# A plain fp32 first block, a new order of VectorE's steps, and Silu in one ScalarE function

### What is the reference?

```python
h = rmsnorm(x, norm_mix)
z = h @ w_in                            # qm, km, vm, om, gates (i, f), qd, kd, vd, gm, gd
qk = silu(causal_conv(concat([qm, km]), conv_w))
qm, km = qk[..., :512], qk[..., 512:]
# mLSTM: q scaled by 128 ** -0.5; scores (q . k) times the decay exp(dm - m_t), then times v
hm = sigmoid(om) * rmsnorm(mlstm(qm, km, vm, i, f), mlstm_gain)
...
# differential attention, branch products, w_out, cross attention,
# top 4 of 32 experts (clamped SwiGLU), final rmsnorm
```

### What was edited?

1. The first block (`qm`) is loaded in two halves straight into a slot of the ring and multiplied in plain fp32 with an unsplit `XF`; `xT` is multiplied by its gain on VectorE into `XF`, and the new step `halve` makes the high and low part of `XF` for the later blocks.
2. x is loaded, squared and normalised in two tiles of 128 tokens. The small inputs get semaphores of their own, and each reader waits for its own. TensorE's warming matmuls are 6 + 6 at the start, and the 8 after `xT` are gone.
3. The gate chain is a step of its own (`gate_chain`), and stands with `lambda` and `gates2` later in the list.
4. `qm` and `km` go through Silu on ScalarE straight into `QK`; the factor 128 ** -0.5 of the queries is put into the product of scores and decay.

```diff
-    normx split split vectors xT split split qm split split lambda gates km gates2 split split vm
-    mls split split vm mls split split om mlo mls mlo split split om mls mlo split split qd mlo
-    split split qd mlnorm split split kd hmT split split kd dfs split split dfa vd dft dfs dfa dfo
+    normx normx vectors xT halve wif split split qm gates split split split split km split split
+    vm lambda gate_chain split split vm om gates2 mls split split om mls mlo split split qd mls mlo
+    split split qd mls mlo split split kd mlo mlnorm split split kd hmT dfs split split dfa vd dft dfs dfa dfo
...
-    act.activation(work[:, i % 4, T:2 * T], work[:, i % 4, 0:T], ACT.Sigmoid).then_inc(conv_sig, 1)
+    done = act.activation(fm(QK)[:, i, :], work[:, i % 4, 0:T], ACT.Silu)
...
-    ins = dve.scalar_tensor_tensor(fm(QK)[:, chunk, :], work[:, chunk % 4, 0:T],
-                                   M_DK ** -0.5 if step == "qm" else 1.0,
-                                   work[:, chunk % 4, T:2 * T], ALU.mult, ALU.mult)
...
-    dve.tensor_tensor(d, A[k % 2][:, 0:3 * P], d, ALU.mult).then_inc(ml_probs, 1)
+    dve.scalar_tensor_tensor(d, A[k % 2][:, 0:3 * P], M_DK ** -0.5, d, ALU.mult,
+                             ALU.mult).then_inc(ml_probs, 1)
...
+    elif step == "halve":                                   # VectorE
+        for h in range(2):
+            cols = slice(h * D, (h + 1) * D)
+            dve.wait_ge(x_hi, h + 1)
+            dve.tensor_tensor(XT[1][:, cols], XF[:, cols], XT[0][:, cols].bitcast(f32),
+                              ALU.subtract).then_inc(x_halved, 1)
...
-            keep_warm(12)
-            pe.wait_ge(consts_done, CONSTS)
-            pe.wait_ge(small_in, 16 * N_SMALL)
+            keep_warm(6)
+            pe.wait_ge(consts_done, 2)
+            pe.wait_ge(gain_in, 16)
+            pe.transpose(A[3][:, 0:KC], vec_rows[0:KC, :], ident[0:KC, 0:KC]).then_inc(vec_ready, 1)
+            keep_warm(6)
...
+            def whole_block():
+                w = ring[:, FIRST, :].rearrange("p (k n) -> p k n", n=BLK)
+                for i in range(2):
+                    n = TILE["qm", 0] + i
+                    wait_evacuated(pe, n - 4)
+                    for j in range(2):
+                        c = (2 * i + j) * P
+                        for kk in range(KC):
+                            if i + j == 0 and kk % 2 == 0:
+                                wait_evacuated(pe, TILE["xT", 0] + kk // 2)
+                            if i + j == 0 and kk % 4 == 0:
+                                pe.wait_ge(first_in[kk // 4], 16)
+                            last = pe.matmul(bank[n % 4][:, j * T:(j + 1) * T], w[:, kk, c:c + P], fm(XF)[:, kk, :],
+                                             start=kk == 0, stop=kk == KC - 1)
+                    last.then_inc(tile_ready, 1)
```

More of the change, by code:

```diff
@@ L42 @@
 SLOTS = 10
+FIRST = 8
 EXPERT_BLOCKS = 6
@@ L74 @@
 EVACUATES = {
-    "xT": "dve", "qm": "dve", "km": "dve", "vm": "act", "om": "act", "qd": "act", "kd": "act", "vd": "act",
+    "xT": "dve", "qm": "act", "km": "act", "vm": "act", "om": "act", "qd": "act", "kd": "act", "vd": "act",
     "hmT": "dve", "memT": "dve", "kx": "act", "vx": "act", "gm": "act", "bm": "dve", "hdT": "dve",
@@ L183, in program @@
         RES, QK, VM, HM, OM, QD, KD, VD, GM = (mat[i] for i in (7, 2, 3, 8, 6, 4, 5, 9, 10))
+        XF = mat[8]
         XN, MEMN, HD, GD, KX, VX, NRM, QX = (mat[i] for i in (9, 2, 8, 6, 9, 6, 8, 10))
@@ L203, in program @@
         slot_no = sb("slot_no", [P, 2 * CAP])
-        head_row = QD[0:M_HEADS, 0:M_HEADS * P].rearrange("h (j p) -> h j p", p=P)
-        vec_rows = QD[0:NVEC, M_HEADS * P:(M_HEADS + 1) * P]
+        vec_rows = VM[0:NVEC, M_HEADS * P:(M_HEADS + 1) * P]
         vec = sb("vec", [P, NVEC])
@@ L221, in program @@
         stat = sb("stat", [P, 64])
-        gate = OM[0:M_HEADS, :].rearrange("h (j t) -> h j t", t=T)
+        gate = QD[0:M_HEADS, :].rearrange("h (j t) -> h j t", t=T)
         a_em = sb("a_em", [P, TT, 2 * M_HEADS])
@@ L227, in program @@
         work_t = sb("work_t", [P, BLK])
+        head_row = work_t[0:M_HEADS, :].rearrange("h (j p) -> h j p", p=P)
         X2T = work[:, :, :].rearrange("p a n -> p (a n)")
@@ L239, in program @@
         consts_done = sem("consts_done")
-        small_in = sem("small_in")
-        x_in, mem_in = sem("x_in"), sem("mem_in")
+        small_in, gain_in, vec_in, w_if_in = sem("small_in"), sem("gain_in"), sem("vec_in"), sem("w_if_in")
+        x_in, mem_in = [sem("x_in0"), sem("x_in1")], sem("mem_in")
         w_loaded = [sem(f"w_loaded{i}") for i in range(SLOTS)]
+        first_in = [sem("first_in0"), sem("first_in1")]
+        x_hi, x_halved = sem("x_hi"), sem("x_halved")
         w_used = sem("w_used")
@@ L282, in program @@
         out_ready, stored = sem("out_ready"), sem("stored")
-        N_SMALL, CONSTS = 14, 14
+        N_SMALL, CONSTS = 5, 14
         bias_in, bgu_in = sem("bias_in"), sem("bgu_in")
@@ L314, in program @@
         gbank, ubank, xbank, tbank = bank[4], bank[5], bank[6], bank[7]
-        HALVED = {"xT": XT, "hmT": HMT, "memT": MEMT, "hdT": HDT, "x1T": X1T}
+        HALVED = {"hmT": HMT, "memT": MEMT, "hdT": HDT, "x1T": X1T}
         HI_PART = [step for step, _ in ORDER if step in HALVED]
-        GAIN = {"xT": "norm_mix", "memT": "norm_mem", "x1T": "norm_xattn"}
+        GAIN = {"memT": "norm_mem", "x1T": "norm_xattn"}
         def wait_evacuated(eng, n):
@@ L331, in wait_split, with turn_of @@
         def wait_split(eng, n, h=1):
-            eng.wait_ge(split_made, 2 * n + h + 1)
+            eng.wait_ge(split_made, 2 * (n - 1) + h + 1)
+        def turn_of(n):
+            return (n + 1) // 2
         def block_done(eng, n):
@@ L368, in _ @@
                        "out": (w_out[0], 0), "qx": (wq_x[0], 0), "wo": (wo_x[0], 0)}
-            sp.dma_start(nat(RES), x[0].rearrange("(t p) d -> p t d", p=P)).then_inc(x_in, 16)
+            for t in range(TT):
+                sp.dma_start(nat(RES)[:, t, :], x[0, t * P:(t + 1) * P, :]).then_inc(x_in[t], 16)
             def small_inputs():
@@ L379, in small_inputs @@
                 sp.dma_start(b_r[:, :], b_router.to_broadcast([P, E])).then_inc(small_in, 16)
+            for h in range(2):
+                rows, cols = slice(h * D // 2, (h + 1) * D // 2), slice(h * KC * BLK // 2, (h + 1) * KC * BLK // 2)
+                sp.dma_start(ring[:, FIRST, cols].rearrange("p (k n) -> p k n", n=BLK),
+                             w_in[0][rows, COL["qm"]:COL["qm"] + BLK].rearrange("(k p) n -> p k n", p=P)
+                             ).then_inc(first_in[h], 16)
+            small_inputs()
             for n, (step, k) in enumerate(BLOCKS):
+                if n == 0:
+                    continue
                 w, c = sources[step] if step in sources else (w_in[0], COL[step])
                 c += k * BLK
[L383 to L386, removed]
+                if n >= 3:
                     wait_split(sp, n - 2)
@@ L558, in link @@
                 act.wait_ge(act_step, n_step[0])
-            def small(dst, src):
-                act.dma_start(dst, src).then_inc(small_in, 16)
             act.wait_ge(consts_done, 1)
@@ L575, in _ @@
                     src = conv_w[0].rearrange("j (r p) -> (j r) p", p=P)
-                small(vec_rows[VCOL[name]:VCOL[name] + n, :], src)
-            small(w_if[:, :].rearrange("p (k n) -> p k n", k=KC),
-                  w_in[0][:, IF_COL:IF_COL + 2 * M_HEADS].rearrange("(k p) n -> p k n", p=P))
+                act.dma_start(vec_rows[VCOL[name]:VCOL[name] + n, :], src).then_inc(
+                    gain_in if name == "norm_mix" else vec_in, 16)
+            act.dma_start(w_if[:, :].rearrange("p (k n) -> p k n", k=KC),
+                          w_in[0][:, IF_COL:IF_COL + 2 * M_HEADS].rearrange("(k p) n -> p k n", p=P)).then_inc(w_if_in, 16)
             def root_mean_square(step, k, src, tiles=range(TT), junk=squares):
@@ L597, in split @@
                 if h == 0:
-                    act.wait_ge(w_loaded[n % 2], 16 * (n // 2 + 1))
-                    if n >= 2:
+                    act.wait_ge(w_loaded[n % 2], 16 * turn_of(n))
+                    if n >= 3:
                         block_done(act, n - 2)
@@ L607, in conv_sigmoid @@
                     act.wait_ge(conv_out, i + 1)
-                    act.activation(work[:, i % 4, T:2 * T], work[:, i % 4, 0:T], ACT.Sigmoid).then_inc(conv_sig, 1)
+                    done = act.activation(fm(QK)[:, i, :], work[:, i % 4, 0:T], ACT.Silu)
+                    if c % 2:
+                        done.then_inc(evac["act"], 1)
             def projection(step, k):
@@ L663, in _ @@
             for step, k in ORDER:
-                if step == "vectors":
-                    act.wait_ge(vec_cols, 1)
+                if step == "wif":
+                    act.wait_ge(w_if_in, 16)
+                    act.wait_ge(consts_done, CONSTS)
```

(89 more changed lines are left out.)

### What did one profiled run look like?

One profiled execution on the slowest core, in us unless ns is written; L12 is line 12 of the kernel. 1 busy time (PEld: TensorE's weight loads), 2 busy tenths in 40 slices (PEclk: granted clock), 3 DMA queues, 4 the chain that ended last, 5 costly groups with the idle time before them and its releaser, 6 DMA issues.

```text
span 1370.8 us, 16800 instructions
## 1 busy us (share of the span) xinstructions
PE 1313.9 (96%) x6908; PEld 694.5 (51%) x6908; DVE 417.3 (30%) x769; ACT 359.1 (26%) x563; POOL 28.4 (2%) x69
## 2 busy tenths in 40 slices
PE   8899999999999999999999999999999999999996
PEld 7799989999888333333333333333333333333332
DVE  5744565666543211211121112111121111121112
ACT  4556556764543111111111111111111111111101
POOL 1000000000020000000000000000000000000000
PEclk9899999999999999999999999999999999999998
DMA  8253543544677899999999999999999999999994
GB/s 273 75 184 125 182 146 142 185 175 143 230 275 327 369 429 427 428 427 429 428 428 428 428 428 428 428 428 428 428 428 428 428 428 429 428 428 428 429 426 203
DMA packets 63549, 470.92 MB, mean 344 GB/s; under 512 B 6645, under 2 KB 6862, under 8 KB 38670
## 3 DMA queue, kind: packets, MB, share of 16 engines
q1 hardware_dynamic: 61980, 469.54, 83.0%
q0 software_dynamic: 320, 0.66, 0.1%
q10 hardware_dynamic: 1202, 0.08, 0.1%
HBM read 469.21 MB, written 1.05 MB: 343 GB/s over the span
## 4 chain that ended last, share of the span: by engine, by line
PE 68%; DMA 26%; DVE 3%; ACT 2%; issue 1%; SPq 0%; DVEq 0%; ACTq 0%
DMA ring<-in_w_gu 26%; PE bank L1290 21%; PE bank L1576 19%; PE bank L1622 12%; PE bank L1508 3%; PE bank L1525 2%; PE bank L1423 2%; PE bank L1325 1%; PE bank L1517 1%; PE bank L1612 1%; PE bank L1569 1%; DVE halves L866 1%; PE bank L1603 1%; ACT halves L602 1%; PE bank L1442 1%
## 5 line engine op out<-in xcount | busy, mean ns | idle before, releaser
L1576 PE MATMUL bank<-ring,mat 128*64 128x512 f32 x2048 | 459.7, 597 | 23.1 <-DMA ring<-in_w_gu 22.8
L1576 PEld LDWEIGHTS bank<-ring,mat 128*64 128x64 f32 x2048 | 138.8, 137 | 323.5 <-issue 267.7
L1290 PE MATMUL bank<-hi,halves 128*128 128x256 f32 x1280 | 235.0, 284 | 2.7 <-DVE lo L890 1.7
L1622 PE MATMUL bank<-ring,work_t 128*64 128x512 f32 x1024 | 229.3, 601 | 0.7 <-ACT work_t L801 0.7
L795 ACT ACTIVATE work<-work 128x512 f32<-128x512 f32 x32 | 20.1, 629 | 715.0 <-DVE work L1173 715.0
L1290 PEld LDWEIGHTS bank<-hi,halves 128*128 128x128 f32 x1280 | 201.2, 192 | 4.0 <-DVE lo L890 2.7
L1290 PE MATMUL bank<-lo,halves 128*128 128x256 f32 x640 | 181.0, 283 | 0.0
L1173 DVE TENSOR_SCALAR work<-bank 128x512 f32<-128x512 f32 x32 | 22.1, 692 | 455.3 <-PE bank L1576 455.3
L866 DVE TENSOR_TENSOR halves<-raw,halves 128x2048 fp32r<-128x2048 f32 x56 | 126.4, 2289 | 57.9 <-ACT halves L602 57.9
L1622 PEld LDWEIGHTS bank<-ring,work_t 128*64 128x64 f32 x1024 | 72.1, 138 | 134.7 <-issue 131.3
L1290 PEld LDWEIGHTS bank<-lo,halves 128*128 128x128 f32 x640 | 122.7, 192 | 0.0
(11 more groups left out here) (252 smaller groups left out, 878.0 us busy)
## 6 DMA issues: line engine op xcount, KB each, us to landing
ring<-in_w_gu SPq DMA_DIRECT2D x127, 2048.0 KB, 39.5
ring<-in_w_dn SPq DMA_DIRECT2D x63, 2048.0 KB, 39.6
raw<-in_w_in SPq DMA_DIRECT2D x16, 2048.0 KB, 8.0
raw<-in_wkv_x SPq DMA_DIRECT2D x4, 2048.0 KB, 8.6
raw<-in_w_branch_m SPq DMA_DIRECT2D x2, 2048.0 KB, 7.8
raw<-in_w_branch_d SPq DMA_DIRECT2D x2, 2048.0 KB, 7.8
raw<-in_w_out SPq DMA_DIRECT2D x2, 2048.0 KB, 7.7
raw<-in_wq_x SPq DMA_DIRECT2D x2, 2048.0 KB, 9.2
```

What stands on the lines that cost most here:

```text
L1290: last = pe.matmul(out, still(a, kk), moving(b, kk), start=kk + a + b == 0, stop=kk == KC - 1 and a == 1)
L1576: last = pe.matmul(dst[half * CAP:(half + 1) * CAP, :], xg[:, 2 * j + k, :], ring[:, slots[j], c:c + HALF], start=False, stop=j + k == 4, ...
L1622: last = pe.matmul(dst[half * CAP:(half + 1) * CAP, 0:cols.stop - cols.start], work_t[:, c * P + h * CAP:c * P + (h + 1) * CAP], ring[:, s ...
```

### What were the times without the change?

| | us |
|---|---|
| median of 3 runs (lowest to highest) | 1372.62 (1371.34 to 1372.93) |
| the profiled execution, its span | 1372.53, 1370.8 |
| TensorE busy | 1313.9 |
| VectorE busy | 417.3 |
| ScalarE busy | 359.1 |
| mean granted clock of TensorE | 0.991 of full speed |

### What was predicted before the run?

TensorE was taken to set the pace in the first 95 us, where the change acts, with gains carrying to the end. Start 7.6 plus gate chain 9.8 minus 2.5 gives 14.9 us, so 1357.7 us, range 1353.5 to 1365.

### Faster or slower?

The kernel needs nearly the same time, 0.25% less.

| | before | after |
|---|---|---|
| median of 11 runs (lowest to highest), us | 1372.73 (1371.34 to 1375.43) | 1368.89 (1367.9 to 1371.36) |
| ratio, 95% interval | | 0.9975 (0.9967 to 0.9983) |
| the profiled execution's span, us | 1370.8 | 1368.9 |
| TensorE / VectorE / ScalarE busy, us | 1313.9 / 417.3 / 359.1 | 1314.5 / 412.0 / 351.6 |
| mean granted clock of TensorE | 0.991 | 0.987 |

The change makes the kernel 0.25% faster, 3.8 us by the medians, where 14.9 were forecast. To see where the gain went, the same point of the work is looked up in both timelines. Points count only where TensorE has done the same steps on both sides; "lead" is the time before minus the time after.

A forecast was written before the change was run, and what follows sets the result against it.

The forecast's parts named there:

- The start gains 7.6 us: First block qm: starts at 11.5 us, takes 13.8 instead of 11.9, ends at 25.3 instead of 32.9; 7.6 us gained.
- The gate chain's wait, 5.31 us, and the half clock behind it go: Ahead of the gate broadcasts: chain runs beneath vm and om, result ready when TensorE comes; 5.3 + 1.9 + 2.6 = 9.8 us gained.
- the first vm block, which was to win 2.6 us of clock: First vm block, 13.47 us before where the next takes 10.91: 2.6 us gained, within the gate chain's 9.8.
- 1.5 us for the mLSTM's first scores (mls) standing next to the gate broadcasts: Between gates2 and first mls, now adjacent: ScalarE's bank copies stand between them, a loss of about 1.5 us.
- a further table load: With Silu instead of sigmoid times product: one more table load, claimed hidden, no time charged.
- About 1 us for the second vm block: Second vm block: may wait about 1 us for km's banks, since a split stands before km's convolution.
- What comes later follows block by block: After the first 95 us: last projections release the expert stream, so the gain should carry through to the end.
- Silu brings nothing on the path: Silu instead of sigmoid times product: takes small work from VectorE, off the path; no gain counted.
- strongest other way: Cold fp32 block waits for weights; starved vm, om hold half clock some 30 us: 1378 us; slower given 0.04.

### Why was the prediction right at the start and wrong in its sum?

The prediction said 1357.7 us (1353.5 to 1365); 1368.89 came out. The main cause of the outcome, 7.4 of the 11 us that are missing: the new list turns the mLSTM output (hmT) behind the second kd block instead of between the two kd blocks. On VectorE both lists put the halving of a weight block (4.49 us, and 1.84 us of waiting for ScalarE's part) ahead of the attention's first softmax quotients; before, TensorE waited 0.49 us for them, and now that hmT stands right ahead of them as well it waits 6.30 us and runs at half clock behind it, and its lead over the kernel before, 11.4 us, shrinks to 4.0. With the quotients put ahead of that halving, and nothing else touched, the changed kernel took 1362.67 us (before on the same chip 1373.43), and the kernel before, with only hmT moved behind the second kd block, showed the same wait of 6.3 us and took 1381.14 us.

Point by point:

- *The start gains 7.6 us.* Right: 8.1. The fp32 block began at 10.74 us (11.5 said) and took 14.05 us (13.8 said, from the price of a warming product of the same shape). It costs 2.1 us more than the three fp32r passes (11.92) and still wins, because it needs no halves. That 8.1 lies so near 7.6 is partly luck: in two other executions of this start the block began at 11.73 and 11.84 us.
- *The gate chain's wait, 5.31 us, and the half clock behind it go.* Right there: no wait ahead of the broadcasts, and 1.99 us for them instead of 3.78. But the first vm block, which was to win 2.6 us of clock, met another wait and ran its first 3.4 us at half clock again.
- *1.5 us for the mLSTM's first scores (mls) standing next to the gate broadcasts.* Too small. The wait was 1.59 us, but 5.5 us of work behind it ran at half clock, which is another 2.7 us. The prediction had read from the trace before that a wait costs clock as well, and didn't charge its own new waits for it. It also held a further table load for hidden; ScalarE's work ahead of this wait has one of 1.28 us (at 77.22), and what it costs was not tested.
- *About 1 us for the second vm block.* It was the first, and cost 2.57 us and 1.7 of clock. The prediction named km's banks; the cause was km's weight block, which SyncE issued at 10.25 us behind five small inputs and which landed 12.3 us later. With that load issued first, the wait was gone and the kernel took 1367.47 us; the wait at the first mls grew to 3.2 us. In three executions without that edit the same load took some 10.1 us after its issue, and the wait was 0 to 0.8 us; so this term differs from one execution to the next, and 2.57 us may be above what the median carries.
- *"What comes later follows block by block", so the gain carries through.* This is the step that failed, by 7.4 us: 5.8 more of waiting and 1.6 of clock. With the wait kept and TensorE held busy through it by products that nobody reads, the clock stayed full and the 1.6 us came back in the timeline. The last of the list's changed lines, where the turning of the mLSTM output (hmT) and the second kd block changed places, stood in the diff and was not costed: hmT holds VectorE and ScalarE for 8.2 us (152.2 to 160.4), with a softmax and a split behind it, while TensorE has one block of about 12 us to do. The carrying itself was right: from the first expert on both kernels take 918 us, and with the quotients put first the lead was 12.6 us at the second transposes of the attention and still 12.6 at the first expert.
- *Silu brings nothing on the path.* Right: alone in the kernel before it measured 1373.53 against 1373.39 us. Its effect within the changed kernel was not measured.

For the two profiled executions the sum of the terms closes. To the 14.9 us forecast come 0.5 us at the start and 2.3 us from three small waits of the kernel before that vanished (0.74, 0.90 and 0.69 us); 2.8 and 3.3 us more than was charged go at the first mls and the first vm block: 11.6, where 11.4 were read at 165.6 us. The 7.4 us of the failed step leave the 4.0 us read at 186.5 us. Until the first expert this execution then lost 2.3 us more, with a stretch at half clock (440 to 445 us) that the profiled execution of before didn't have. Its own time was 1370.6, so it lies above its kernel's median.

The prediction's strongest other way, 1378 us, came near the mechanism: it had the reordered VectorE starve TensorE and hold its clock at half. That happened ahead of the first vm block and, most of all, ahead of the attention, which it did not name; its other half, an fp32 block that starts cold and waits for its weights, did not (the clock was 1.00 from 10 to 14 us). It was priced as an unlikely whole, when a part of it could be read from the list.

### What carries over to other kernels?

Where every engine walks through one list, a step moved for one engine moves on all of them. For each changed neighbourhood add up what VectorE and ScalarE must do between the last product they wait for and the result that TensorE needs, in list order, against the block that TensorE has meanwhile. A result that unblocks TensorE at once belongs ahead of preparation for a later block: here one swap in the list gave 6 to 7 us (6.1 in the timeline, 6.9 with an uncertainty of 3 by the ratios), more than the 3.8 of the whole change. And price a new wait with its clock: 1.6 us of waiting were followed by 5.5 us of work at half speed.

### What did the runs show of the hardware?

- The granted clock can fall while TensorE is busy. In the run with seven unread products between the gate broadcasts and the first mLSTM scores, TensorE was busy for all of the 3 us from 76 to 79 and all of the next one, and the clock was 0.75 and then 0.50. What preceded were products with 4 rows (4x256, and four of 4x4). The Trainium skill, "TensorE: Matmul & The Clock Gate", section "What's actually happening", says that "the default state is throttled, and activity releases the throttle"; the half clock behind each wait of the changed kernel agrees with it, the fall in this busy stretch doesn't follow from it. Why the clock fell there no run shows.
- The delay of the fall isn't fixed to the wait: the clock fell about 3 us into the wait that began at 165.57 us (0.97 on average to 168.8, 0.50 from 169), and about 0.7 us into the one that began at 79.2 (0.93 from 79 to 80, then 0.50).
- A full-fp32 product of 128x128 by 128x256 took 14.05 / 32 = 0.44 us, three fp32r passes of the same shape 11.92 / 32 = 0.37 us.
